# Seventeen dummy products in three waits of TensorE, in the memory attention of an eight-core decoder layer

## The chip, the cores and the metric

One Trainium2 chip; the program runs on 8 of its cores, four on each of two dies. The metric is the device time of the slowest core, in microseconds. Every core computes 32 of the 256 tokens, and no data goes from core to core.

## The reference

One layer, in fp32, at a width of 1024 and 256 tokens:

```
h = x + concat(norm(dilated(q_a, k_a, v_a)), norm(stick(q_b, k_b, v_b))) @ w_out
# memory cross-attention, 4 heads of 128, 256 memory tokens
q = rmsnorm(split(rmsnorm(h) @ w_q));  k, v = split(rmsnorm(mem) @ w_kv);  k = rmsnorm(k)
p = softmax(q @ k.T * 128 ** -0.5)
h = h + merge(p @ v) @ w_o
# PEER: product keys choose 16 of 16384 experts for each of 8 heads
sc = einsum(rmsnorm(h) @ w_q_peer, sub_keys);  experts, g = top16 of the pair sums
h = h + sum_k g_k * gelu(x_n . u[expert_k]) * v[expert_k]
```

The dummy products enter none of this.

## The kernel before, in words

The kernel gives each engine one program, written out by hand, and semaphores order them. TensorE (`pe`) projects queries and keys, attends, projects out, and after that comes the **memory's attention**, which this change touches:

1. `project_own(Q_MEM, ...)` (L525) makes the memory's query; ScalarE scales it into `parts_sb` (`taken[Q_MEM]`, L852).
2. `turn_part` (L536) turns it through a product with the identity; VectorE scales it into `qm` (L1283), which raises `mq_ready`.
3. The scores (L677) are made from `qm` and `k_memt` in bank 4. VectorE takes their maximum (L1289), ScalarE their exponential (L965), which raises `m_exp`.
4. Two transposes (L681) turn the probabilities into bank 5. VectorE scales them into `mprobs_t` (L1296), which raises `m_probs_t`.
5. Sixteen products (L686) mix the raw memory rows with the probabilities into banks 6 and 7, and VectorE takes each bank (L1300).
6. The value projection (L696), a turn (L536), three dummy products (L559), the output projection (L712) and two turns follow.

Then come the PEER queries (L525, four units of 32 products), the key scores (L735), the choice of experts by VectorE (`choose`), and the gathers of expert rows by GpSimd (L430, L437), 28 of 1 MB and 8 of half a MB. VectorE takes their dot products (L1410), and TensorE adds them up (L765). SyncE streams the weights in 32 halves of 1 MB through a ring of 8 slots (L365), and `w_used` gives a slot back.

A product in fp32 stands in the trace as two matmul records, each with its weight load: the 16 products of L686 are 32 records, and three dummy products are 6.

`keep_warm(n, b)` is a helper that the kernel has already. It is called four times before the change, for 6, 9, 3 and 2 products, 20 in all:

```
def keep_warm(n, b):
    for _ in range(n):
        pe.matmul(ps[:, b, 0:P], ident[:], ident[:], start=True, stop=True)
```

It neither waits for a semaphore nor raises one. Nobody reads what it writes.

Of the kernel before, what the change touches and what calls it, by code (L numbers as in the profile page):

```python
# [124 lines left out]
def hybrid_layer(nc, x, mem, weights, keys, ffn_gain_row, cols, consts, uv_rows, out):  # L125
    with ExitStack() as ctx:
# [316 lines left out]
        def _(pe):  # L443
# [90 lines left out]
            def turn_part(part, b):  # L534

                return pe.transpose(ps[:, b, 0:P], part, ident[:])  # L536
# [19 lines left out]
# [4 lines that stand above are left out]
# [111 lines left out]

            pe.wait_ge(taken[Q_MEM], 1)
            turn_part(parts_sb[:, 0, :], 2).then_inc(mq_turned, 1)
            pe.wait_ge(mk_ready, 1)
            pe.wait_ge(mq_ready, 1)
            for c in range(MH):
                ins = pe.matmul(ps[c * OWN:(c + 1) * OWN, 4, 0:SEQ], qm[:, c, :], k_memt[:, c, :], start=True, stop=True)  # L677
            ins.then_inc(m_scores, 1)
            pe.wait_ge(m_exp, 1)
            for s in range(NT):  # L680
                ins = pe.transpose(ps[:, 5, s * P:(s + 1) * P], mprobs[:, s * P:(s + 1) * P], ident[:])  # L681
            ins.then_inc(m_probs_turned, 1)
            pe.wait_ge(m_probs_t, 1)
            for k in range(KD):
                for s in range(NT):
# [828 lines left out]
```

## Time and profile before

| what | value |
|---|---|
| time, median of 3 runs | 238.19 us (236.83 to 242.46) |
| the profiled execution's own time | 236.63 us |
| its span, slowest core (core 1) | 234.8 us |
| spans of the eight cores | 226.5 to 234.8 us |
| TensorE, VectorE, ScalarE, GpSimd busy on core 1 | 62%, 55%, 29%, 21% |
| HBM read on core 1 | 72.10 MB |

The span runs from the first to the last instruction of a core; the time adds 1.8 us that lie around it. Busy shares are averages over stages with quite different limits. The granted clock is TensorE's, as a share of full speed: 1.00 is 2.4 GHz, 0.50 is 1.2 GHz, and cores 0 and 1 show 0.81 in the place of 1.00 from about 70 us on. "Issue" is idle time of an engine that waited for nothing that the profile shows.

### The profile page before, as it was taken

How to read it: one execution, taken by the hardware profiler on the slowest of the kernel's cores; microseconds unless marked ns; L12 is line 12 of the kernel's file. 1: busy time of each engine (PE TensorE's matmuls, PEld its weight loads, DVE VectorE, ACT ScalarE, POOL GpSimd, SP SyncE). 2: the span in 40 equal slices, each digit the busy share in tenths (PEclk: the TensorE clock that was granted, in tenths of full speed). 3: DMA queues.
4: the chain of work that ended last, by engine and by line, in shares of the span. 5: the costliest groups of instructions: out<-in, count | busy, mean ns of one | idle time of the engine just before them, and what ended most of it. 6: DMA issues, size and time to landing. Idle time of an engine off the chain costs nothing.

```text
span 234.8 us, 4276 instructions; the slowest of 8 cores (226.5 to 234.8 us)
## 1 busy us (share of the span) xinstructions
PE 145.3 (62%) x1710; PEld 109.1 (46%) x1710; DVE 128.5 (55%) x433; ACT 67.4 (29%) x170; POOL 48.2 (21%) x52
## 2 busy tenths in 40 slices
PE   7599999998999996589989032302350606050444
PEld 7489888885777875278868011101120202020200
DVE  0298866488184415421219759989644434344650
ACT  4660688656726430301011382020000000000000
POOL 3100000000000000000006234334444234457700
PEclk9979999999998888758888655655665565556565
DMA  6999999999999999995993999999999999999991
GB/s 185 279 330 334 326 347 332 350 336 336 288 311 368 332 324 345 335 327 158 290 310 120 289 325 335 325 339 343 329 343 335 336 341 345 345 336 329 334 321 36
DMA packets 11476, 72.50 MB, mean 309 GB/s; under 512 B 1344, under 2 KB 1600, under 8 KB 3776
## 3 DMA queue, kind: packets, MB, share of 16 engines
q1 hardware_dynamic: 6176, 38.61, 50.5%
q0 software_dynamic: 5184, 33.56, 42.5%
q8 instruction: 13, 0.21, 0.4%
q14 instruction: 7, 0.06, 0.1%
q10 hardware_dynamic: 96, 0.07, 0.1%
HBM read 72.10 MB, written 0.13 MB: 308 GB/s over the span
## 4 chain that ended last, share of the span: by engine, by line
PE 33%; DMA 28%; DVE 22%; ACT 7%; issue 6%; POOL 1%; SPq 1%; POOLq 0%; DVEq 0%; ACTq 0%
DMA room<-uv_rows,expert_i 20%; PE ps L513 6%; PE ps L525 5%; PE ps L454 5%; PE ps L465 5%; DMA room<-uv_rows,halved_i 5%; DVE room L1410 4%; DMA room<-weights 4%; DVE junk L1356 3%; PE ps L686 2%; PE ps L765 2%; ACT w_hi L832 2%; POOL room L437 1%; DVE ring_lo L1071 1%; PE ps L712 1%
## 5 line engine op out<-in xcount | busy, mean ns | idle before, releaser
L765 PE MATMUL ps<-room,k_memt 128*32 128x256 f32 x256 | 28.9, 619 | 64.3 <-DVE k_memt L1420 60.7
L1410 DVE SCALAR_TENSOR_TENSOR room<-room,mem_rows 128x1024 f32<-128x1024 f32 x32 | 38.5, 1223 | 29.7 <-DMA room<-uv_rows,expert_i 29.1
L765 PEld LDWEIGHTS ps<-room,k_memt 128*32 128x32 f32 x256 | 10.6, 163 | 82.2 <-DVE k_memt L1420 65.9
L430 POOL DMA_INDIRECT room<-uv_rows,expert_i x28 | 34.4, 1229 | 48.8 <-DMA room<-uv_rows,expert_i 33.1
L340 POOL TENSOR_TENSOR stage<-stage 128x4 f32<-128x4 f32 x1 | 0.2, 198 | 114.7 <-DVE stage L1339 114.7
L525 PE MATMUL ps<-room,turned 128*32 128x128 f32 x576 | 20.8, 299 | 2.9 <-issue 2.5
L1018 ACT ACTIVATE acts<-dots 128x4 f32<-128x4 f32 (+1 forms) x9 | 1.9, 207 | 70.4 <-DVE room L1410 70.4
L525 PEld LDWEIGHTS ps<-room,turned 128*32 128x32 f32 x576 | 17.7, 120 | 5.0 <-issue 4.1
L1071 DVE TENSOR_TENSOR ring_lo<-room,w_hi 128x2048 fp32r<-128x2048 f32 x6 | 13.7, 2288 | 8.4 <-ACT w_hi L832 8.4
L465 PE MATMUL ps<-stage,x_rows 128*128 128x256 f32 x64 | 16.3, 413 | 1.2 <-ACT room L811 1.2
L465 PEld LDWEIGHTS ps<-stage,x_rows 128*128 128x128 f32 x64 | 12.9, 206 | 4.2 <-ACT room L811 2.0
L437 POOL DMA_INDIRECT room<-uv_rows,halved_i x8 | 10.6, 1328 | 4.4 <-PE ps L765 1.9
L832 ACT ACTIVATE w_hi<-room 128x2048 fp32r<-128x2048 f32 x5 | 9.6, 1913 | 3.5 <-DMA room<-weights 3.4
L1077 DVE SCALAR_TENSOR_TENSOR x_lo<-ps,gain,x_hi 128x128 fp32r<-128x128 f32 x16 | 4.4, 344 | 9.1 <-ACT x_hi L837 9.1
L811 ACT ACTIVATE room<-ps,gain 128x256 f32<-128x256 f32 x16 | 6.6, 471 | 6.3 <-PE ps L465 6.3
L536 PE MATMUL ps<-ident,parts_sb 128*128 128x128 f32 x9 | 3.0, 361 | 8.6 <-ACT parts_sb L852 8.0
L559 PE MATMUL ps<-ident 128*128 128x128 f32 x40 | 6.8, 331 | 1.7 <-POOL ident L400 1.7
L513 PE MATMUL ps<-x_hi,w_hi 128*128 128x256 f32 x32 | 5.7, 347 | 2.3 <-DVE w_hi L1122 2.3
L559 PEld LDWEIGHTS ps<-ident 128*128 128x128 f32 x40 | 6.3, 244 | 1.7 <-POOL ident L400 1.7
L513 PEld LDWEIGHTS ps<-x_hi,w_hi 128*128 128x128 f32 x32 | 5.3, 246 | 2.5 <-ACT x_hi L837 2.5
L1356 DVE SCALAR_TENSOR_TENSOR junk<-const,stage 128x54 f32<-128x54 f32 (+1 forms) x31 | 6.2, 254 | 0.1
L536 PEld LDWEIGHTS ps<-ident,parts_sb 128*128 128x128 f32 x9 | 1.4, 153 | 10.4 <-ACT parts_sb L852 9.0
(209 smaller groups left out, 257.3 us busy)
## 6 DMA issues: line engine op xcount, KB each, us to landing
room<-weights SPq DMA_DIRECT2D x31, 1024.0 KB, 15.5
x_rows<-x SPq DMA_DIRECT2D x2, 512.0 KB, 4.5
room<-weights SPq DMA_DIRECT2D x2, 512.0 KB, 9.7
mem_rows<-mem SPq DMA_DIRECT2D x1, 1024.0 KB, 24.0
stage<-keys SPq DMA_DIRECT2D x1, 1024.0 KB, 14.4
const<-consts SPq DMA_DIRECT2D x1, 619.0 KB, 25.3
normed<-x SPq DMA_DIRECT2D x4, 128.0 KB, 9.7
gain_row<-ffn_gain_row SPq DMA_DIRECT2D x1, 512.0 KB, 12.9
```

The source lines that it names most:

```text
L430: pool.indirect_dma_start(out=place, out_offset=None, in_=uv_rows, in_offset=bass.IndirectOffsetOnAxis(ap=expert_i[:, j // TOPK, j % TOPK: ...
L437: pool.indirect_dma_start(out=place[:, w * D:(w + 1) * D], out_offset=None, in_=halves, in_offset=bass.IndirectOffsetOnAxis(ap=halved_i[:, ...
L454: ins = pe.matmul(bank(b + t), x_[:, 4 * a + k, t * P:(t + 1) * P], w[:, k, :], start=(a == 0 and k == 0 and m == 0), stop=(a == 1 and k = ...
L465: ins = pe.matmul(ps[:, b, k % 2 * SEQ:][:, 0:SEQ], x_rows[:, s, k * P:(k + 1) * P], weighed[s], start=(s == 0), stop=(s == 1))
L513: ins = pe.matmul(ps[:, b + c // 2, (c % 2) * SEQ:][:, 0:SEQ], w[:, k, c * P:(c + 1) * P], x_[:, 4 * a + k, :], start=(a == 0 and c % 2 == ...
L525: ins = pe.matmul(ps[c * OWN:(c + 1) * OWN, b, 0:P], turned[:, 4 * a + k, :], raw_of(n)[:, k, c * P:(c + 1) * P], start=(first and k == 0) ...
L559: pe.matmul(ps[:, b, 0:P], ident[:], ident[:], start=True, stop=True)
L765: ins = pe.matmul(ps[q * OWN:(q + 1) * OWN, 5, 0:FQ], spread[:, j, :], gathered[j % GSLOTS][:, D + q * FQ:][:, 0:FQ], start=(j == 0), stop ...
L832: act.activation(hi_of(n), raw_of(n), ACT.Copy).then_inc(w_hi_ready, 1)
L1071: dve.tensor_tensor(lo_of(n), raw_of(n), hi_of(n).bitcast(F32), ALU.subtract).then_inc(w_lo_ready, 1)
L1356: step.on(dve.scalar_tensor_tensor(match[:, k, 0:n], iota_cand[:, 0:n], best_at[:, half, k:k + 1], cand_id[:, half, 0:n], ALU.is_equal, AL ...
L1410: dve.scalar_tensor_tensor(row, row, 1.0, x_rep, ALU.mult, ALU.mult, accum_out=dots[:, j:j + 1]).then_inc(dots_done, 1)
```

## The change

Three calls of `keep_warm` are added to TensorE's program, all into bank 0: four products behind the turn of the query (ahead of the waits for `mk_ready` and `mq_ready`), eight behind the scores (ahead of the wait for `m_exp`), and five behind the turned probabilities (ahead of the wait for `m_probs_t`). No other engine's program is touched.

```diff
             pe.wait_ge(taken[Q_MEM], 1)
             turn_part(parts_sb[:, 0, :], 2).then_inc(mq_turned, 1)
+            keep_warm(4, 0)
             pe.wait_ge(mk_ready, 1)
             pe.wait_ge(mq_ready, 1)
             for c in range(MH):
                 ins = pe.matmul(ps[c * OWN:(c + 1) * OWN, 4, 0:SEQ], qm[:, c, :], k_memt[:, c, :], start=True, stop=True)
             ins.then_inc(m_scores, 1)
+            keep_warm(8, 0)
             pe.wait_ge(m_exp, 1)
             for s in range(NT):
                 ins = pe.transpose(ps[:, 5, s * P:(s + 1) * P], mprobs[:, s * P:(s + 1) * P], ident[:])
             ins.then_inc(m_probs_turned, 1)
+            keep_warm(5, 0)
             pe.wait_ge(m_probs_t, 1)
```

## Rows read from the trace of the kernel before

**Rows 1.** Page, busy time of TensorE; clock and DMA share in 40 equal slices

```profile
PE 145.3 (62%) x1710; PEld 109.1 (46%) x1710; DVE 128.5 (55%) x433; ACT 67.4 (29%) x170; POOL 48.2 (21%) x52
PEclk9979999999998888758888655655665565556565
DMA  6999999999999999995993999999999999999991
```

**Rows 2.** Cores: span and mean granted clock

```profile
core 0: 232.2 us, clock 0.747
core 1: 234.8 us, clock 0.742
...
core 6: 233.6 us, clock 0.788
```

**Rows 3.** Chain that ended last, core 1: start, duration, what

```profile
96.81 0.37 PE ps L536
97.20 0.36 DVE qm L1283
97.70 0.97 PE ps L677 x8
...
100.13 0.70 PE ps L681 x2
...
101.52 5.77 PE ps L686 x32
107.29 2.29 PE ps L696 x64
...
111.19 2.29 PE ps L712 x64
...
114.73 2.75 PE ps L525 x77
117.49 0.84 issue
118.33 2.04 PE ps L525 x51
...
126.03 0.17 DVE expert_i L1365
```

**Rows 4.** Stretches, core 1: busy us (records) by engine, then clock, DMA share, GB/s

```profile
94.50:97.90 3.40, 2.18 (x39) 1.63 (x42) 1.15 (x7) 1.74 (x7) 0.00 (x0) 0.81 0.99 328
98.10:104.60 6.50, 4.32 (x24) 3.41 (x18) 1.71 (x8) 0.66 (x2) 0.00 (x0) 0.50 0.98 325
...
105.00:107.00 2.00, 2.00 (x18) 2.00 (x16) 0.69 (x1) 0.00 (x0) 0.00 (x0) 0.81 0.82 303
```

**Rows 5.** Dummy products of before, core 1, timeline and group (mean ns)

```profile
110.21 0.98 PE L559 MATMUL ps<-ident 128*128 128x128 f32 x6
...
L559 PE MATMUL ps<-ident 128*128 128x128 f32 x10 | 1.7, 308 | 0.0
```

**Rows 6.** The same products on core 6, timeline

```profile
101.08 6.75 PE L686 MATMUL ps<-mprobs_t,mem_rows 128*128 128x128 f32 x32 [0.70 <-DVE mprobs_t L1296]
...
110.37 0.83 PE L559 MATMUL ps<-ident 128*128 128x128 f32 x6
```

**Rows 7.** Page, the queue that brings instructions

```profile
q8 instruction: 13, 0.21, 0.4%
```

**Rows 8.** Chains of cores 1 and 6, idle time put down to issue

```profile
87.97 1.66 issue
...
116.59 1.72 issue
```

**Rows 9.** Stretches of core 1, columns as in rows 4

```profile
89.63:117.49 27.86, 22.89 (x380) 18.84 (x380) 8.53 (x30) 3.75 (x13) 0.00 (x0) 0.74 0.89 288
...
107.00:110.00 3.00, 2.53 (x67) 2.08 (x65) 0.69 (x1) 0.37 (x1) 0.00 (x0) 0.81 0.29 74
...
126.00:229.00 103.00, 31.39 (x346) 13.75 (x338) 63.27 (x232) 11.98 (x35) 43.93 (x35) 0.58 0.97 326
```

## The prediction

> **What bounds the kernel now.** I read the cores first. Core 1 ends last, at 234.8 us, and core 6 is 1.2 us behind it [rows 2]. The page's 40 slices then part the span in two. From about 130 us to the end the DMA engines are full, and the clock of TensorE sits near half without harm; before that TensorE is busy nearly all the time [rows 1]. The stretch from 126 to 229 us confirms it: DMA share 0.97 while TensorE has 31.39 us of work in 103 us [rows 9]. These gathers begin when the first experts are numbered, at 126.03 us on the chain [rows 3], and they take as long whenever they begin. So a microsecond won or lost on the path ahead of the first experts should reach the end nearly whole, and nothing done to TensorE behind them counts.
>
> The memory's attention lies on that path. On the chain the reader should see alternation: a short piece of TensorE, then a wait for VectorE or ScalarE, until the mix (L686) keeps TensorE alone for 5.77 us [rows 3]. The three waits at issue are short. From the turn (start 96.81) to the scores (97.70) are 0.89 us; from the scores to the transposes (100.13) 2.43 us; from the transposes to the mix (101.52) 1.39 us [rows 3].
>
> The clock is the third view. In the 3.40 us ahead of 97.9 TensorE was busy for 2.18 us, and then the grant fell from 0.81 to 0.50 (1.2 GHz). It stayed there from 98.1 to 104.6 and was back at 0.81 from 105 on, behind some 3 us of unbroken mixing [rows 4]. More than half of the mix therefore ran slow. Core 6 ran all but the end of its mix at the low level, and its same 32 records took 6.75 us [rows 6].
>
> **The change part by part.** I make the sum on core 1, against the profiled execution: a span of 234.8 and a time of 236.63 us.
>
> *Price of a dummy.* Three of them, 6 records, took 0.98 us at 0.81, one record alone 0.308 us [rows 5]. In a row each further record adds (0.98 - 0.308) / 5 = 0.134 us. On core 6, at full clock, the same six took 0.83 us [rows 6], 0.11 us each by the same division with about 0.28 for one. At half clock I take core 6's mix, the same shape: 6.75 / 32 = 0.21 us [rows 6]. These are the bounds. Core 1 should run at 0.134 if its clock holds.
>
> *Four behind the query's turn.* The turn's 2 records and the 8 new ones need 10 x 0.134 = 1.34 us before the scores can enter; the scores entered 0.89 us behind the turn's start. VectorE's scaling of `qm` still ends in time and no longer sets the start. Cost: about **+0.5 us**. Behind the waiting scores stand only their maximum and the exponential, so all of this is on the path. The VectorE work on the root of the query runs meanwhile and hides nothing more. At half clock it is 10 x 0.21 - 0.89 = +1.2; at full clock +0.2.
>
> *Eight behind the scores.* The scores occupy TensorE's entry for about 0.55 us of their 0.97, my estimate from the 8 records less the length of the last one. Sixteen records are then 2.14 us; together 2.7 us against the 2.43 us that passed. Cost: **+0.25 us**; at full clock the wait covers them (0), at half clock 0.85 + 16 x 0.21 = 4.2, +1.8.
>
> *Five behind the turned probabilities.* Two transposes and 10 records are 12 x 0.134 = 1.61 us, against 1.39. Cost: **+0.25 us** (0 at full clock, 12 x 0.21 = 2.5, +1.1, at half).
>
> *The mix.* With the clock held, 32 records take 31 x 0.134 + 0.31 = 4.46 us in the place of 5.77: **-1.3 us**. The bounds are 0 (the clock falls at the same place) or +1 (all of it slow, as on core 6). On core 6 the clock held would give 31 x 0.11 + 0.28 = 3.7, so -3.0 us. No operation waits on the new products, and they wait on nothing: bank 0 was read by `taken[Q_MEM]`, ahead of the turn. No DMA is issued by them. SyncE's loads wait for `w_used` of the value projection, which moves with the path.
>
> *The instructions themselves.* Here is a term that has nothing to do with the clock. Twice on core 1 TensorE stops in the middle of identical, ready products for "issue": 1.66 us at 87.97 [rows 8] and 0.84 us at 117.49, on the chain [rows 3]. Between the two stand 380 matmul records and as many weight loads [rows 9]. The instruction queue brought 13 packets for TensorE's 3,420 instructions [rows 1, 7], some 263 to a packet, so 760 are three packets, and I read both stops as waits for the next packet. On core 6 the second stop is 1.72 us [rows 8], at the same instruction. It falls 77 records into the PEER queries [rows 3], because TensorE runs through the preceding packet (L712, the turns, and those 77) faster than a packet arrives. The change puts 34 records and their 34 loads ahead of it, so the boundary moves to record 43 of these queries, and the boundary before it moves from the output projection (L712) into the end of the value projection (L696). If a packet is asked for when the one ahead of it begins, the request goes out some 2.4 us earlier, in the stretch from 107 to 110 us where the DMA share is only 0.29 [rows 9], and is needed only about 1.2 us earlier. I expect most or all of the 0.84 us to go: between 0 and **-0.8 us**, and I take -0.7. Where another boundary comes to lie (further on in the PEER queries 2 and 3, which nobody waits for before the choice for the first half is made) it costs nothing on the path.
>
> The Trainium skill (Runtime: NRT & Kernel Launch, section "Instruction fetch mechanics") says that instructions come in blocks of 256 over the engine's own queue, the next while the current one runs, and that a crossing is mostly hidden. By the first half of that rule the two stops lie 760 / 256, three blocks, apart, and the trace agrees; by the second they would be something else and would not move, and the trace speaks against it. That is rival 3.
>
> **Sum.** +0.5 + 0.25 + 0.25 - 1.3 - 0.7 = **-1.0 us** on core 1. The other cores gain as much or more: core 6 about +0.4 - 3.0 - 1.2 = -3.8. Core 0, which also runs at 0.81, loses its low stretch too, but is 2.6 us ahead of core 1 [rows 2]. So core 1, or whichever core is granted 0.81 and is late, still sets the time: 236.63 - 1.0 = 235.6. The profiled execution lies 1.56 us below the median of the three runs, so against the median of 238.19 it is **237.1 us**.
>
> **The rivals.**
>
> 1. *The clock falls all the same, ahead of the second group.* On core 1 the fall comes at about 98 us, 1.1 us behind the turn [rows 4], and only four new products stand before it. Then sixteen records run at 0.21: +0.5 + 1.8 and, if the grant comes back behind them, +0.25 - 1.3, with -0.7 from the instructions: +0.5. If it comes back only in the mix, it is +0.5 + 1.8 + 1.1 + 0 - 0.7 = +2.7, 240.9 us. If moreover the instructions' stop stays, +3.4, 241.6 us, which is **slower than before**. What decides is the grant in the second wait, since half rate makes those sixteen records longer than the wait that they are to fill. For it: the products before the fall are the same as before. Against it: the 0.5 us and more of added work just ahead of the fall, on top of 2.18 in 3.40. Chance 0.20 for the whole of it (0.08 for the milder form).
> 2. *The whole gain arrives on every core, and more.* If the core that ends last is one with grant 1.00 in most executions, the gain is that of core 6, and the end moves to the next core: -2.5 to -4 us, 234.9 us as its middle. For it: core 6 is only 1.2 us behind core 1 [rows 2]. Against it: core 1 held 0.81 from 70 us on. Chance 0.17.
> 3. *The instruction stop stays*, because packets are asked for by time and not by place, or it moves to another product on the path. Then -0.3, 237.9 us. Chance 0.15.
> 4. *It does not do what it says*: the identity's products keep no clock up, and every wait still ends as before, or the dummies only delay. Then +1.0 at 0.81, with the fall as before more like +2: 239.7. The kernel's own call of 6 records at 110.21 shows no fall behind it [rows 5, 4], but that proves little. Chance 0.05.
>
> **How the numbers follow.** The forecast has 0.43, rival 1 0.20, rival 2 0.17, rival 3 0.15, rival 4 0.05. The range leaves out the worst of rival 1 and the best of rival 2, and adds that medians of three runs here spread by several us (236.83 to 242.46): 234.3 to 240.3. Two per cent, 4.8 us, is about what a measurement of this kernel can tell from no change. Faster by more needs 233.4 or less, rival 2 at its far end: 0.07. Slower by more needs 243.0, beyond rival 1: 0.04. The rest is within.
>
> **What would show it.** In the profile of the changed kernel, each with its opposite: the clock of core 1 stays at 0.81 (others at 1.00) from 94 us through the mix, and the mix takes 4.4 to 4.6 us on a core at 0.81, 3.7 on one at 1.00; the scores start 1.3 us (1.1 at 1.00) behind the turn; the transposes start within 2.8 us of the scores; the waits for `m_exp` and `m_probs_t` are gone from TensorE's idle time; the stop in the PEER queries comes 43 records in, and is short or absent. I am wrong if the low grant still stands in the second wait, if the stop is as long as before at its new place, or if the gathers no longer follow the first experts.

## The result, and the profile after

The changed kernel takes 236.10 us (median), the kernel before, beside it on the same chips, 238.81 us. The ratio is **0.9875**, with a 95% interval of 0.9848 to 0.9902: 3.0 us faster, where the prediction had 1.1 us against the median. Measured once more it is 0.9901 (0.9864 to 0.9938), some 2.3 us. Comparisons use undisturbed executions alone. The profiled execution took 235.79 us; before it was 236.63.

The page of its slowest core answers to [rows 1], [rows 7]:

```profile
PE 146.0 (62%) x1744; PEld 109.6 (47%) x1744; DVE 128.7 (55%) x433; ACT 67.1 (29%) x170; POOL 46.3 (20%) x52
PEclk9979999999999997799998755755775755566575
DMA  8899999999999999997998999999999999999971
...
q8 instruction: 14, 0.23, 0.4%
```

There are 34 records more, and a fourteenth packet of instructions. In the DMA line slices 19 and 22, which stood at 5 and 3 before, stand at 7 and 8. The cores, answering to [rows 2], have closed up:

```profile
core 0: 234.0 us, clock 0.799
core 1: 230.4 us, clock 0.780
...
core 6: 231.4 us, clock 0.797
```

The slowest core is another one, and none was held at 0.81 in this execution. Core 6 shows what the change does at full grant. Its chain **before**, beside [rows 6] and [rows 8] (start, duration, what):

```profile
96.11 0.49 PE ps L536
...
97.12 1.11 PE ps L677 x8
...
99.69 0.70 PE ps L681 x2
...
107.83 1.93 PE ps L696 x64
...
114.28 2.31 PE ps L525 x77
...
118.31 1.73 PE ps L525 x51
```

and **after**, answering to [rows 3] (three calls add three lines, so the scores are L678, the transposes L683, the mix L689, the value projection L699):

```profile
95.01 0.33 PE ps L536
95.34 0.89 PE ps L559 x8
96.23 0.57 PE ps L678 x8
96.80 1.98 PE ps L559 x16
98.78 0.22 PE ps L683 x2
99.00 1.12 PE ps L559 x10
100.12 3.57 PE ps L689 x32
103.69 1.93 PE ps L699 x64
...
110.13 1.43 PE ps L525 x43
111.56 0.10 issue
111.66 2.62 PE ps L525 x85
```

Two things are to be seen. The 32 records of the mix take 3.57 us on the chain where they took 6.75, and no wait is left between the turn and the value projection. And the stop inside the PEER queries, 1.72 us at record 77, has become 0.10 us at record 43. The stretches of core 6, first before, then after (columns as in [rows 4]), give the clock:

```profile
95.00:103.60 8.60, 5.32 (x35) 3.33 (x28) 2.34 (x10) 1.92 (x7) 0.00 (x0) 0.50 1.00 347
```

```profile
95.00:103.60 8.60, 8.59 (x77) 7.96 (x77) 3.03 (x11) 1.55 (x6) 0.00 (x0) 1.00 0.99 340
104.00:110.00 6.00, 5.36 (x137) 4.48 (x125) 1.67 (x6) 0.65 (x2) 0.00 (x0) 1.00 1.00 328
```

TensorE is busy for 8.59 of 8.60 us at full clock in the place of 5.32 at half. On core 0 the grant had already fallen ahead of the first group, so its products ran at 1.2 GHz and took 1.32 us in the place of 0.89, and the clock came back before the mix (stretches, then the chain's piece):

```profile
95.80:99.10 3.30, 2.77 (x38) 2.30 (x31) 1.14 (x6) 1.63 (x7) 0.00 (x0) 0.50 0.97 333
99.30:107.00 7.70, 7.70 (x72) 7.17 (x71) 2.37 (x8) 0.66 (x2) 0.00 (x0) 1.00 1.00 336
```

```profile
98.42 1.32 PE ps L559 x8
```

Read from all eight cores' traces, as means over the cores (us). The first experts are VectorE's first write of expert numbers, which ends at 124.2 us on core 1 (the 126.03 of [rows 3] is a later one), and the gathers last from their first packet to their last:

| kernel | scores to value projection | value projection to first experts | first experts | gathers last |
|---|---|---|---|---|
| before | 9.35 | 15.87 | 121.8 | 101.7 |
| changed | 7.46 | 14.02 | 119.3 | 104.5 |
| changed, again | 7.58 | 14.08 | 118.8 | 102.8 |

From the scores on, the memory's attention gave 1.8 to 1.9 us and the PEER stage as much again. Ahead of the scores the first group costs 0.4 to 0.5 us, and the gathers took some of the gain back. In the first of the two profiles they took all of it: the mean span of the eight cores is 231.2 us there, against 231.0 before. The 3.0 us rest on the repeated executions, and not on this pair of profiles.

### The profile page after: what moved, and what is told of

Read it like the earlier page. It is cut to its first block, busy times and chain, and to the rows that moved or that the text cites. A ratio compares the mean times of both kernels' runs of the same rounds, so it can differ in the third digit from the quotient of the medians.

```text
span 234.0 us, 4344 instructions; the slowest of 8 cores (229.8 to 234.0 us)
## 1 busy us (share of the span) xinstructions
PE 146.0 (62%) x1744; PEld 109.6 (47%) x1744; DVE 128.7 (55%) x433; ACT 67.1 (29%) x170; POOL 46.3 (20%) x52
## 4 chain that ended last, share of the span: by engine, by line
DMA 41%; PE 33%; DVE 10%; issue 6%; ACT 4%; POOL 3%; POOLq 1%; SPq 1%; DVEq 0%; ACTq 0%
DMA room<-uv_rows,expert_i 32%; PE ps L513 6%; PE ps L525 6%; DMA room<-uv_rows,halved_i 5%; PE ps L454 5%; DMA room<-weights 4%; PE ps L465 4%; POOL room L437 2%; PE ps L559 2%; PE ps L768 2%; ACT w_hi L835 2%; PE ps L689 2%; DVE ring_lo L1074 1%; PE ps L478 1%; PE ps L699 1%
## 5 line engine op out<-in xcount | busy, mean ns | idle before, releaser
L430 POOL DMA_INDIRECT room<-uv_rows,expert_i x28 | 32.9, 1174 | 51.9 <-DMA room<-uv_rows,expert_i 41.2
L525 PE MATMUL ps<-room,turned 128*32 128x128 f32 x576 | 23.1, 307 | 5.6 <-issue 5.2
L525 PEld LDWEIGHTS ps<-room,turned 128*32 128x32 f32 x576 | 18.8, 123 | 8.7 <-issue 7.8
L465 PE MATMUL ps<-stage,x_rows 128*128 128x256 f32 x64 | 14.8, 384 | 1.2 <-ACT room L814 1.2
L465 PEld LDWEIGHTS ps<-stage,x_rows 128*128 128x128 f32 x64 | 11.9, 190 | 3.7 <-ACT room L814 2.0
L559 PE MATMUL ps<-ident 128*128 128x128 f32 x74 | 11.4, 311 | 1.7 <-POOL ident L400 1.7
L559 PEld LDWEIGHTS ps<-ident 128*128 128x128 f32 x74 | 10.8, 227 | 2.1 <-POOL ident L400 1.7
L1080 DVE SCALAR_TENSOR_TENSOR m_lo<-ps,gain,m_hi 128x128 fp32r<-128x128 f32 x16 | 4.3, 343 | 2.2 <-ACT m_hi L840 2.2
```

The lines of the kernel that those rows point to most:

```text
L430: pool.indirect_dma_start(out=place, out_offset=None, in_=uv_rows, in_offset=bass.IndirectOffsetOnAxis(ap=expert_i[:, j // TOPK, j % TOPK: ...
L465: ins = pe.matmul(ps[:, b, k % 2 * SEQ:][:, 0:SEQ], x_rows[:, s, k * P:(k + 1) * P], weighed[s], start=(s == 0), stop=(s == 1))
L525: ins = pe.matmul(ps[c * OWN:(c + 1) * OWN, b, 0:P], turned[:, 4 * a + k, :], raw_of(n)[:, k, c * P:(c + 1) * P], start=(first and k == 0) ...
L1080: ins = dve.scalar_tensor_tensor(lo[at_], ps[:, b, k % 4 * P:(k % 4 + 1) * P], gains[:, k:k + 1], hi[at_].bitcast(F32), ALU.mult, ALU.subt ...
```

## The experiments

The question was what share is the clock's and what share is that of the instruction boundary, which any added instructions would move. All kernels ran in five rounds, beside the kernel before. `tiny(n, b)` is a product of 32 columns of weights and one column of data; `wide(n, b)` streams 512 columns of the identity in one product, the work of four dummies in two records.

**e1_tiny: the instructions without the work.**

```diff
-            keep_warm(4, 0)   keep_warm(8, 0)   keep_warm(5, 0)
+            tiny(4, 0)        tiny(8, 0)        tiny(5, 0)
```

> Seventeen products in the same three places, each cut to 32 columns of weights and one column of data: the instructions and their count stay (34 matmul records, 34 weight loads), the array's work is gone. Theory C (the gain is the clock's): the low grant stands in the memory's attention as before, the mix takes 5.2 to 6.8 us as before, and the time is within 0.3% of before. Theory I (the gain is that of the moved instruction stop): the stop in the PEER queries, 0.4 to 2.0 us by core before, is gone although the clock falls as before, and the time is about 0.5% below before. If both hold, the mix stays long, the stop is gone, and the ratio is 0.993 to 0.998 against 0.9875 of the whole change.

Ratio **0.9908** (0.9869 to 0.9947). Chain of core 5, mix and then PEER queries:

```profile
101.84 6.71 PE ps L695 x32
...
114.98 3.67 PE ps L525 x128
```

The mix is as slow as before, 6.71 us, with the clock at 1.2 GHz ahead of it (stretch of the same core):

```profile
95.00:101.00 6.00, 3.81 (x63) 2.27 (x53) 2.36 (x12) 1.92 (x7) 0.00 (x0) 0.50 1.02 343
```

And yet all 128 records of the PEER queries run without a stop, on every core. The means over the cores say the same: 9.69 us from the scores to the value projection, 14.35 from there to the first experts. So the moved boundary is worth 0.9% by itself (0.5 to 1.3), without the clock being held. I had expected 0.2 to 0.7%.

**e2_wide and e15_wide_again: the work nearly without the instructions.**

```diff
-            keep_warm(4, 0)   keep_warm(8, 0)   keep_warm(5, 0)
+            wide(1, 0)        wide(2, 0)        wide(1, 0)
```

> The same array work in four products of 512 columns (one, two and one in the three waits, one product's worth less in the last): 8 matmul records in the place of 34. Theory C: the clock holds, the mix takes 3.7 us at full grant, and the ratio is about 0.99. Theory I: the instruction boundary moves by 8 records alone, so the stop in the PEER queries comes 69 records in and lasts 0.5 to 2 us, close to before; the ratio is that of before (1.00). If both hold, the mix is short, the stop stays, and the ratio lies between that of the whole change and 1, about 0.992.

> The wide dummies once more, for a narrower interval: the clock's share alone, with 8 records of shift. Theory C alone: 0.987 to 0.991. Both theories with equal parts: 0.991 to 0.995.

Ratios 0.9896 (0.9827 to 0.9966) and, with more executions, **0.9933** (0.9901 to 0.9965). Core 5 of the second:

```profile
100.29 3.68 PE ps L695 x32
...
110.42 2.09 PE ps L525 x69
112.51 1.37 issue
113.88 1.95 PE ps L525 x59
```

The clock holds, and the mix takes 3.68 us. The stop stays at 1.37 us and stands at record 69: 77 less the 8 added records. The place is what the count of instructions says, to the record. From the value projection to the first experts it is 16.01 us, as before. The clock alone is worth 0.7 to 1.0% by these two ratios, and the product of the two parts, 0.9908 x 0.9933 = 0.984, agrees with the 0.9875 and 0.9901 of the whole as far as the intervals allow.

**e8_changed_again: is it one core or all?**

> The changed kernel once more, beside the kernel before on the same chip. Expected: ratio 0.985 to 0.991. Theory N (the gain is that of eight cores together): the mean span of the eight cores falls by about as much as the slowest one's. Its rival, that only the slowest core gains: the slowest span falls by 2 us or more and the mean by less than 1.

Ratio 0.9901. The slowest span falls from 234.8 to 231.8 us on average, and the mean of the eight from 231.55 to 229.36: 3.0 and 2.2 us. Every core gains, by 0.8 to 3.7 us on average. Why the slowest gains more than the mean was not isolated; the stop and the low grant, which vary between cores, may be the reason. The profile also shows what is left of both. On core 4 the stop stands at record 43 and is not gone, and on core 3 the second group runs partly at half clock (each from its core's chain):

```profile
109.14 1.43 PE ps L525 x43
110.57 1.09 issue
```

```profile
98.98 2.54 PE ps L559 x16
```

**e10_first_tiny and e11_mid_tiny: which wait matters?**

```diff
-            keep_warm(4, 0)            (e10)
+            tiny(4, 0)
-            keep_warm(8, 0)            (e11)
+            tiny(8, 0)
```

> The changed kernel with the first four products made tiny: the instruction count stays, the array's work in the first wait is gone. If the first group is needed to hold the clock, the low grant stands at the scores or in the second wait on some cores, and the mix starts 1 to 3 us later behind the turn on those (the eight products run at half rate): ratio 0.99 to 1.0. If the second group alone holds it, the mix still takes 3.7 us at full grant, starts 0.3 us earlier than in the changed kernel, and the ratio is 0.986.

> The changed kernel with the eight products behind the scores made tiny. If the second wait is where the clock is lost, the mix is long again (5 to 6.5 us) on most cores, while the PEER stop stays away: ratio as of the tiny kernel, 0.991. If the first and third group hold the clock, the mix takes 3.7 us and the ratio is 0.986.

Ratios 0.9860 (0.9819 to 0.9901) and 0.9855 (0.9809 to 0.9902): neither is needed by itself. Core 6 of e10 shows the mechanism of rival 1, the eight products at half rate:

```profile
97.80 3.29 PE ps L559 x16
```

They took 3.29 us where they take 1.98, and the transposes came 4.2 us behind the scores. This was so on three of the eight cores, and the mix still ran in 3.74 us on all of them. In e11 the clock held through the mix on six cores; on the other two it was low from 94 to 104 us, and the mix took 3.9. The stop at record 43 of the PEER queries was there on two cores of each, 1.1 to 2.5 us. Each group repairs part of what the others leave, and these intervals do not rank the three kernels.

**e6_early_only, e7_after_early, e9_best, e12_fill_behind_k, e13_fill_alone: moving the boundary for its own sake.** The stop of 1.66 us in the first output projection [rows 8], at record 851 counted from the start, is 2 to 3.5 us on most cores. Forty records put ahead of it should move it out of the dense stretch. The first two kernels put them behind the third mixing step of the stick values (e6 on the kernel before, e7 on the changed one), e9 behind the dilated scores, and e12 and e13 behind the memory's key projection, with wide dummies (e9, e12) or without any (e13).

```diff
 e6, e7   for q in range(4):
+             if q == 3: tiny(20, 1)
              mix_rows(V_B, q, sticks, b_mixed, pxb_ready)
 e9       ins.then_inc(a_scores, 1)
+         tiny(20, 2)
 e12, e13 project_rows(K_MEM, 1, 6, (m_hi, m_lo))
+         tiny(20, 2)
```

> The kernel before, without the seventeen products, with twenty tiny ones (32 columns of weights, one of data) behind the third mixing step of the stick values, at about 57 us, where TensorE waits for ScalarE. They move each later instruction boundary 40 records ahead. Theory I: the stop of 1.7 to 3.5 us in the first output projection (87.97 us on core 1 of before) goes, and so does the one in the PEER queries, while the clock in the memory's attention still falls; if TensorE's path sets the end, the gain is 2 to 3.5 us (ratio 0.985 to 0.99). Rival, that the DMA engines set the end and TensorE's path counts only where it leaves them a hole: the output projection comes 2 to 3 us earlier, but the holes at 106 to 112 and 118 to 126 us are what is won or lost, and the gain is less than 1.5 us. If the stops are not instruction fetches, they stay where they are and the ratio is 1.00 to 1.005.

> The changed kernel with the same twenty tiny products at about 57 us. If path and instruction stops set the end: 2 to 3 us below the changed kernel, a ratio of 0.975 to 0.98 to before. If the DMA engines set it: within 1 us of the changed kernel (0.983 to 0.989), as its holes are nearly closed already.

Ratios 1.0033 (0.9990 to 1.0076) and 0.9999 (0.9962 to 1.0036). Both missed. The stop in the output projection went, as expected, but a larger one came, at record 598. On core 3 of e6:

```profile
63.72 4.35 issue
```

and core 3 of e7 has another, ahead of the key scores, at record 1359:

```profile
119.39 1.75 issue
```

In e6 what was won at two boundaries was lost at 598. In e7 it was lost there and at the key scores, and the whole gain of the seventeen products, clock included, was gone with it.

> The wide dummies (8 records) and twenty tiny products behind the dilated scores, at about 64 us: behind the boundary that stopped the early kernels at record 598, ahead of the one at 725. Boundaries from 725 on move 40 records ahead, later ones 48. Theory I: no stop at 598, none in the first output projection (2 to 3.5 us before), none in the PEER queries, none at the key scores (where 74 records too many put one), clock held; the first experts are numbered 3 to 5 us earlier than before, and the ratio is 0.972 to 0.982. If the DMA engines' traffic sets the end whatever the path does, the ratio is 0.985 to 0.99, as for the changed kernel. If a stop only moves to another place, 0.99 to 1.0.

Ratio 0.9952 (0.9923 to 0.9981). The stop at 598 was still there; I had taken it for an effect of what stood ahead of the scores. Core 1 shows it cutting the tiny products in two, the columns being those of the chain:

```profile
63.05 0.22 PE ps L571 x25
63.27 5.53 issue
68.80 0.39 PE ps L571 x14
```

Before, record 598 lay in the memory's key projection, whose records last a quarter of a microsecond each, and TensorE came to it at 71.6 us on core 1, 2.5 us after its packet had landed. Filled with short records it came there at 63. So the filling has to stand behind 598.

> The wide dummies (8 records) and twenty tiny products behind the second half of the memory's key projection, past record 598, at about 71 us. The stop at 598 cannot grow, since nothing is put ahead of it; boundaries from 725 on move 40 records ahead. Theory I: no stop of 5 us at 598, none in the first output projection, none in the PEER queries, clock held; the turn of the query stands 1.5 to 2.5 us earlier than in the changed kernel, and the ratio is 0.970 to 0.982. If a stop only goes elsewhere or the DMA engines' traffic sets the end: 0.985 or more.

> The kernel before with the twenty tiny products at the same place alone. Theory I: the stops in the first output projection and in the PEER queries are gone, the clock falls in the memory's attention as before, the first experts are numbered 2 to 4 us earlier: ratio 0.982 to 0.99. If the clock is the main thing: 0.995 to 1.0.

Ratios **0.9835** (0.9798 to 0.9872) and 0.9910 (0.9873 to 0.9947). Timeline of e12's core 6 through the values' mixing, a turn, and the output projection (start, duration, engine, line):

```profile
80.52 2.33 PE L478 MATMUL ps<-room 128*32 128x64 f32 x128
...
84.37 1.95 PE L525 MATMUL ps<-room,turned 128*32 128x128 f32 x64
```

and its chain further on:

```profile
98.88 3.68 PE ps L702 x32
...
109.01 3.67 PE ps L525 x128
```

Neither the output projection nor the PEER queries stop, and the clock holds through the mix. A smaller stop has come in their place, at record 978, in the memory's query projection: 0.3 to 0.9 us on seven cores, here on core 6:

```profile
90.41 0.57 issue
```

e12, at 232.18 us against 236.58 beside it, is the fastest kernel of the study, though it was not run beside the changed kernel. Most of its cores number their first experts at 116.4 to 117.3 us. Core 4 still shows a late packet, a stop of 2.77 us inside its value mixing (L478), and its first experts come at 120.9; core 7's come at 119.7.

**e14_double: the dummies past their waits.**

```diff
-            keep_warm(4, 0)   keep_warm(8, 0)   keep_warm(5, 0)
+            keep_warm(8, 0)   keep_warm(16, 0)  keep_warm(10, 0)
```

> Eight, sixteen and ten products in the three waits. At full grant 18, 34 and 22 records of 0.11 us are 2.0, 3.9 and 2.4 us against waits of 0.9, 2.4 and 1.4: the mix starts 3.5 us later than before and 2.6 to 3 us later than in the changed kernel. The instruction boundary of the key scores comes in with 68 records, as with 74 in the kernel with early tiny products: a stop of 1 to 2 us there. Theory of the path: ratio 1.000 to 1.008. If the DMA engines hide the delay: 0.99.

Ratio **1.0146** (1.0104 to 1.0188), worse than expected. Core 2:

```profile
95.86 1.79 PE ps L559 x16
...
98.21 3.77 PE ps L559 x32
...
102.20 2.23 PE ps L559 x20
...
119.40 2.05 issue
```

From the scores to the value projection it is 10.36 us (7.5 in the changed kernel), and the boundary at record 1359 has come to the key scores: 2.05 us here, 3.29 on core 5, against nothing. Delay and stop together make the first experts 4.8 us later than in the changed kernel, and the time follows. That the path ahead of the first experts reaches the end is seen at both extremes: e12 numbers them 4.0 us earlier than before and is some 4.2 us faster, e14 numbers them 2.3 us later and is some 2.8 us slower.

## Why the prediction was right in direction and small in size

**What bounds the kernel: mostly right.** Work ahead of the first experts does reach the end. That the gathers "take as long whenever they begin" was too strong: their mean length over the cores was 101.7 us before, and 104.5 and 102.8 in the two profiles of the changed kernel, whose gathers begin 2.5 and 3.1 us earlier. In e14, which begins them 2.0 us later than before, it was 103.6, so the length varies by as much without an early start, and what part of the loss is the early start's stays open.

**Price of a dummy: right.** 8, 16 and 10 records took 0.89, 1.98 and 1.12 us on core 6, 0.11 to 0.12 each at full grant.

**The three waits: right for a core at full grant, a little too dear in the sum.** The scores start 1.22 us behind the turn's start (I had 1.1), the transposes 2.55 us behind the scores (I had within 2.8), and the mix 1.34 behind the transposes, all from core 6's chain. The sum had +0.5, +0.25 and +0.25 for a core at 0.81; over the eight cores the three stretches grew by 0.4, 0.1 and 0.0 us.

**The mix: right at either grant, but the sum took the lower one.** It took 3.74 us from first start to last end, on all eight cores, where I had 3.7 for a core at full grant. A core at 0.81 with the clock held is seen in e2, on cores 0 and 1: 4.44 and 4.43 us, where I had 4.46. The term of the sum was -1.3; the mean over the cores fell by 2.0, from 5.78 to 3.74.

**The instruction boundary: place right, size a little small.** The stop stands at record 43, and the 0.10 us on core 6 was 1.72. I took -0.7 on core 1 and -1.2 on core 6. The runs put the whole at 0.9%, some 2 us, and the mean from the value projection to the first experts fell by 1.85 us. The stops of before average 1.0 us over the cores. In that profile two cores ran these products at 0.81, which makes up part of the rest. Another part is that the clock falls in a long stop: on core 5 of before (its chain) the 51 records behind the stop took 2.66 us, with a mean grant of 0.61, against 1.73 on core 6, and the rest of the stage began at 1.2 GHz.

```profile
113.93 1.99 issue
115.92 2.66 PE ps L525 x51
```

That the stops are waits for the next packet, which I had argued from counts, the traces show directly. TensorE's instructions come in packets of 16,384 bytes on queue 8. The fourteen profiles have 187 stops of over 0.25 us at records 598, 851, 978, 1231 and 1359 (or one record on), and each ended 1.0 to 1.6 us behind the landing of such a packet. On core 6 of before TensorE passed record 1105, one block earlier, at 111.71 us; the packet started at 116.04 and landed at 116.9, and TensorE went on at 118.31. Between the two places it had work for 4.87 us at full grant (6.59 less the stop). In the changed kernel the same two places lie 6.02 us of work and waits apart, so the packet is there in time, or nearly. On core 4 of e8 it started only 5.12 us behind record 1105, and the stop was 1.09 us.

**The Trainium skill's rule** (Runtime: NRT & Kernel Launch, "Instruction fetch mechanics") stands in its first half. Records 598, 851, 1231 and 1359 are two, three and one block apart: 633 records over five blocks are 126.6 each, twice that 253, and the rest of the 256 would be TensorE's few other instructions. Its second half, that a crossing is mostly hidden, holds here for most of the 13 crossings and fails for those behind dense short products: the two at 851 and 1231 stopped every core before, by 0.37 to 3.46 us, and the one at 598 in e9 by up to 5.8.

**The step that failed** is the last of the sum: "core 1, or whichever core is granted 0.81 and is late, still sets the time". I priced the change on the core that by my own sum gains least from it, since two cores of the profiled execution were held at 0.81. Where a pair of cores is held so ahead of the first experts, the step is right: in the four profiles that show it (before, e1, e2, e6) one of the pair ended last. But it is not the rule. The other ten profiles, that of the changed kernel among them, show no core at 0.81 there, and over twelve executions of the changed kernel each of the eight cores was the slowest at least once. What counts is the gain common to all, 2.2 us in the mean span and 3.0 in the slowest. That is the case of rival 2, -2.5 to -4 us, to which I had given 0.17, and at its lower edge: core 6, from which its price came [rows 6], had the longest mix of the eight. With the average of the eight cores in the place of core 1 the terms are +0.6 for the waits, -2.0 for the mix and -1 to -1.85 for the stop: -2.4 to -3.3. The measured 3.0 lies between, and the 2.3 of the second measurement just beside. How much of the 3.0 is chance, through cores held at 0.81 in some executions before and perhaps in none of those after, stays open.

**The rivals.** Rival 1 was seen in part, and at a small price: on core 0 the first group ran at 1.2 GHz, on core 3 of e8 part of the second did as well, which made its memory attention 1.0 us longer than the others', and in e10 the second ran low on three cores, which cost each 1.5 to 1.75 us. The clock was back for the mix each time. Rival 3 is refuted by e1 and e2, since the stop goes by place. Rival 4 is refuted by e2: array work from the identity alone keeps the clock up, in four instructions as in seventeen. That e1 does not keep it up with 34 records in the same places shows that it is the work, not the instructions.

## What to carry to other kernels

Dummy products in TensorE's waits pay only as far as they end with the wait; doubled, they cost more than they had won, in part through a stop that their number brought to the key scores. Added instructions have a second effect, which can be as large and of either sign: they move the places at which TensorE waits for its next block of instructions, and a dense run of short products behind such a place turns it into a stop. Before judging an edit of TensorE's program, look for "issue" in the midst of ready, identical products, count the records between two such stops, and try the same number of instructions without the work. And where the slowest core changes from execution to execution, price a change on the typical core, not on the one that happened to be last in the profiled execution.

## What the runs showed of the hardware that was not expected

The cost of a crossing depends on how fast the block ahead of it is used up. In e9 on core 1 the 128 records of L478 and the short ones behind them took 3 us, and the stop was 5.53 us; with the same boundary in the key projection it was nothing. On core 6 of the changed kernel TensorE reached its boundary in the PEER queries and waited 0.10 us; in e15, with 26 records fewer ahead of it, 1.07 us on the same core. In the kernel before, the packet for record 1231 started 2.8 to 4.3 us behind record 1105, took 0.9 to 1.8 us, and TensorE went on 1.1 to 1.6 us later. An estimate from these: a block that is used up in less than some 5 to 7 us ends in a stop while the weights stream.

Four wide products hold the clock through the mix as well as seventeen small ones: the mix took 3.84 us from first start to last end on all eight cores of e15, against 3.74.
